# Mixing stage: convolution ahead of a score step, a new order for recurrence, compression and modulation, one exponential for the short steps

## The diff under test

The convolution on VectorE goes ahead of the scores of step 2 (the third step), the gates and the decay on ScalarE ahead of its exponentials, and the ratio ahead of the second half of an input projection. The recurrence on VectorE goes behind the scores of step 5. On TensorE the second half of the last input projection goes ahead of the turns of step 2, the compression ahead of the values of step 2, and pieces of modulation, the sum for the recurrent half's norm and its output projection are ordered anew. In steps 4 and 5 VectorE subtracts the maximum itself, ScalarE does one exponential for all eight heads, and VectorE sums the rows.

```diff
--- before.py
+++ after.py
@@ -687,30 +687,30 @@
             pe_gates(l)
             pe_in(l, 1, 0)
             pe_scores(l, 3)
+            pe_in(l, 1, 1)
             pe_turns(l, 2)
-            pe_in(l, 1, 1)
+            for n_ in range(2):
+                pe_compress(l, n_)
             pe_values(l, 2)
             pe_turns(l, 3)
-            for n_ in range(2):
-                pe_compress(l, n_)
+            pe_mod(6 * l)
             pe_values(l, 3)
-            pe_mod(6 * l)
             for n_ in range(2):
                 pe_compressed(l, n_)
             pe_mod(6 * l + 1)
             pe_scores(l, 4)
             pe_scores(l, 5)
             pe_mod(6 * l + 2)
+            pe_mod(6 * l + 3)
             pe_turns(l, 4)
-            pe_mod(6 * l + 3)
             pe_turns(l, 5)
+            pe_mod(6 * l + 4)
+            pe_lru_sum(l)
             pe_values(l, 4)
-            pe_mod(6 * l + 4)
             pe_values(l, 5)
             pe_mod(6 * l + 5)
-            pe_lru_sum(l)
+            pe_project_out(l, 0, 0, ylT, "yl", l)
             pe_mod_turn(6 * l + 5)
-            pe_project_out(l, 0, 0, ylT, "yl", l)
             for tk in range(2):
                 b, (s, n) = banks.take("yT", l, tk)
                 P.wait_ge(s, n)
@@ -765,12 +765,16 @@
                           bias[:, h0:h0 + per, :], MUL, ADD)
                     banks.back(V, "s", l, i, g, j0)
             V.red(st[:, 0:8], s_[:, :, 0:nk], MAX, neg=True)
+            if br == 0:
+                V.tt(s_[:, :, 0:nk], s_[:, :, 0:nk], bc(st[:, 0:8], 2, nk), ADD)
             V.mark("max", l, i)
 
         def dve_values(l, i):
             tk, br = its[i]
             st = sts[i]
             V.wait_ge(*at["exp", l, i])
+            if br == 0:
+                V.red(st[:, 8:16], sbuf[i % 2][:, :, 0:15], ADD)
             V.recip(st[:, 16:24], st[:, 8:16])
             V.tt(st[:, 24:32], st[:, 16:24], gates[:, tk, br:24:3], MUL)
             if br == 0 and tk == 0:
@@ -895,33 +899,33 @@
             dve_scores(l, 1)
             dve_branch_gates(l)
             dve_in(l, 0)
+            dve_conv(l)
             dve_scores(l, 2)
-            dve_conv(l)
             dve_values(l, 0)
             dve_values(l, 1)
+            dve_log_a(l)
             V.ts(mz, x3, ALPHA, None, MUL, None)
-            dve_log_a(l)
             dve_scores(l, 3)
+            dve_ratio(l)
             dve_in(l, 1)
-            dve_ratio(l)
             dve_values(l, 2)
-            dve_recur(l)
+            dve_mod(6 * l)
             dve_values(l, 3)
-            dve_mod(6 * l)
             dve_compressed(l)
             dve_mod(6 * l + 1)
             dve_scores(l, 4)
             dve_scores(l, 5)
+            dve_recur(l)
+            dve_mod(6 * l + 2)
             dve_lru_out(l)
-            dve_mod(6 * l + 2)
             dve_mod(6 * l + 3)
+            dve_mod(6 * l + 4)
             dve_values(l, 4)
-            dve_mod(6 * l + 4)
             dve_values(l, 5)
             V.mark("osum", l)
-            dve_mod(6 * l + 5)
             V.wait_ge(*at["lru rms", l])
             V.recip(ss[:, 2:4], ss[:, 0:2])
+            dve_mod(6 * l + 5)
             dve_mod_turn(6 * l + 5)
             for dh in range(2):
                 dve_add_out(l, 0, 2, 0, dh)
@@ -946,8 +950,11 @@
             s_, st = sbuf[i % 2], sts[i]
             nk = 15 if br == 0 else 128 * (tk + 1)
             A.wait_ge(*at["max", l, i])
-            for h in range(8):
-                A.act(s_[:, h, 0:nk], s_[:, h, 0:nk], ACT.Exp, bias=st[:, h:h + 1], acc=st[:, 8 + h:9 + h])
+            if br == 0:
+                A.act(s_[:, :, 0:nk], s_[:, :, 0:nk], ACT.Exp)
+            else:
+                for h in range(8):
+                    A.act(s_[:, h, 0:nk], s_[:, h, 0:nk], ACT.Exp, bias=st[:, h:h + 1], acc=st[:, 8 + h:9 + h])
             A.mark("exp", l, i)
 
         def act_turns(l, i):
@@ -1015,11 +1022,11 @@
             act_in(l, 0)
             act_turns(l, 0)
             act_turns(l, 1)
+            act_lru_gates(l)
+            act_decay(l)
             act_exps(l, 2)
-            act_lru_gates(l)
             act_in(l, 1)
             act_turns(l, 2)
-            act_decay(l)
             act_exps(l, 3)
             act_turns(l, 3)
             act_gelus(l)
```

## The program it belongs to

```python
h = x @ w_in[l] + b_in[l]
xc = causal_conv(lru_x, conv_w, width=4) + conv_b
r, i = sigmoid(xc @ wa + ba), sigmoid(xc @ wx + bx)      # 8 blocks of 64
log_a = -8 * r * softplus(-lam)
a = exp(log_a); u = sqrt(-expm1(2 * log_a)) * (i * xc)
h_t = a_t * h_{t-1} + u_t                                # scan over the tokens
y_lru = h * gelu(gate)
kc, vc = (gelu(flat(blocks + pos) @ w1 + b1) @ w2 + b2)  # 15 compressed blocks
for branch in (compressed, selected, window):            # 8 heads
    p = softmax(q @ k.T - slope * dist);  o += sigmoid(g) * (p @ v)
mix = concat(rms_norm(y_lru), rms_norm(o)) @ w_out
x = layer_norm(ALPHA * x + mix)
# for the second block, independent of x:
mod = silu(c) @ w_mod + b_mod                            # 12 pieces, 6 per layer here
```

## The kernel as it stood

| what | before |
|---|---|
| median of 3 executions | 3992.12 us (3991.05 to 3992.42) |
| the profiled execution, its span | 3994.03 us, 3992.2 us |
| TensorE (PE) busy | 3738.5 us, 94% |
| VectorE (DVE), ScalarE (ACT) busy | 1940.2 us, 1100.2 us |
| granted TensorE clock, mean | 0.97 |

### One profiled run, no edit

One profiled execution on the slowest core, in us unless ns is written; L12 is line 12 of the kernel. 1 busy time (PEld: TensorE's weight loads), 2 busy tenths in 40 slices (PEclk: granted clock), 3 DMA queues, 4 the chain that ended last, 5 costly groups with the idle time before them and its releaser, 6 DMA issues.

```text
span 3992.2 us, 58689 instructions
## 1 busy us (share of the span) xinstructions
PE 3738.5 (94%) x25080; PEld 2649.9 (66%) x25080; DVE 1940.2 (49%) x3526; ACT 1100.2 (28%) x1715; POOL 315.6 (8%) x205
## 2 busy tenths in 40 slices
PE   8999999999989999999999699898799999999998
PEld 6689889898876898898988465656653333333333
DVE  4585666768555856767685324445522111111111
ACT  2323244444523232444445112233210000000001
POOL 0013200000000132000000000111100000000000
PEclk9899999999988999999999899999889999999999
DMA  4535344444435343344444322111259999999996
GB/s 189 222 127 169 128 149 167 160 174 172 172 128 221 128 169 127 145 168 165 171 171 146 123 90 95 50 56 64 110 223 414 427 428 427 428 427 428 428 427 269
DMA packets 80748, 846.44 MB, mean 212 GB/s; under 512 B 8864, under 2 KB 11040, under 8 KB 12224
## 3 DMA queue, kind: packets, MB, share of 16 engines
q1 hardware_dynamic: 80480, 842.60, 53.9%
HBM read 841.52 MB, written 1.05 MB: 211 GB/s over the span
## 4 chain that ended last, share of the span: by engine, by line
PE 78%; DMA 12%; DVE 8%; ACT 2%; issue 1%; POOL 0%; DVEq 0%; ACTq 0%; SPq 0%
PE bank L85 77%; DMA ring<-in_w_gu_dram 11%; DVE arena L121 2%; PE bank L98 1%; ACT arena L111 1%; DVE arena L135 1%; DVE arena L189 1%; DVE arena L183 1%; DVE arena L153 0%; DVE arena L129 0%; DVE arena L195 0%; DVE arena L147 0%; DVE arena L165 0%; ACT L111 0%; DMA ring<-in_w_inA_dram 0%
## 5 line engine op out<-in xcount | busy, mean ns | idle before, releaser
L85 PE MATMUL bank<-arena 128*128 128x32 bf16 (+9 forms) x10060 | 983.0, 298 | 60.7 <-DVE arena L121 43.1
L85 PEld LDWEIGHTS bank<-arena 128*128 128x128 bf16 (+4 forms) x10060 | 558.7, 125 | 478.9 <-issue 343.7
L111 ACT ACTIVATE arena<-bank 128x256 f32<-128x256 f32 (+2 forms) x499 | 229.6, 460 | 1534.8 <-PE bank L85 1325.5
L121 DVE TENSOR_TENSOR arena<-arena 128x512 bf16<-128x512 bf16 (+5 forms) x894 | 557.1, 657 | 99.5 <-ACT arena L111 85.3
L85 PE MATMUL bank<-ring,arena 128*64 128x512 f32 (+1 forms) x1968 | 502.8, 595 | 40.6 <-DMA ring<-in_w_gu_dram 38.9
L85 PE MATMUL bank<-xT,ring 128*128 128x256 f32 x2016 | 463.1, 388 | 13.7 <-DMA ring<-in_w_inA_dram 11.5
L85 PE MATMUL bank<-xhi,uhi 128*128 128x256 f32 x1552 | 453.5, 292 | 14.5 <-DVE arena L127 8.7
L85 PE MATMUL bank<-xlo,uhi 128*128 128x256 f32 x1552 | 437.2, 282 | 0.0
L85 PE MATMUL bank<-xhi,ring_rounded 128*128 128x256 f32 x1552 | 435.0, 280 | 0.0
L85 PEld LDWEIGHTS bank<-xT,ring 128*128 128x128 f32 x2016 | 386.7, 195 | 67.0 <-issue 11.4
L85 PEld LDWEIGHTS bank<-ring,arena 128*64 128x64 f32 (+1 forms) x1968 | 170.4, 144 | 362.3 <-issue 280.3
(11 more groups left out here) (123 smaller groups left out, 2919.4 us busy)
## 6 DMA issues: line engine op xcount, KB each, us to landing
ring<-in_w_gu_dram SPq DMA_DIRECT2D x97, 2048.0 KB, 24.3
ring<-in_peer_u_dram SPq DMA_DIRECT2D x128, 1024.0 KB, 6.9
ring<-in_peer_v_dram SPq DMA_DIRECT2D x128, 1024.0 KB, 5.0
arena<-in_w_dn_dram SPq DMA_DIRECT2D x62, 2048.0 KB, 22.4
arena<-in_w_gu_dram SPq DMA_DIRECT2D x43, 2048.0 KB, 22.3
ring<-in_w_hg_dram SPq DMA_DIRECT2D x14, 2048.0 KB, 7.7
ring<-in_w_mod_dram SPq DMA_DIRECT2D x12, 2048.0 KB, 7.8
ring<-in_w_inA_dram SPq DMA_DIRECT2D x8, 2048.0 KB, 8.2
```

What stands on the lines that cost most here:

```text
L85: i = self.e.matmul(o, l, r, start=start, stop=stop)
L111: self.e.activation(o, i, f, scale=scale, **kw).then_inc(self.sem, 1)
L121: self.e.tensor_tensor(o, a, b, op).then_inc(self.sem, 1)
```

## A guess before measuring

TensorE bounds the mixing, slowed by two waits: 7.3 + 3 + 3.1 + 5.4 - 3.3 - 5 = 10.5 us a layer, twice 21 us, so 3971 us, range 3961 to 3981 us.

## Timing with the edit

Run time stayed within half a per cent, down by 0.23%.

| | before | after |
|---|---|---|
| median of 9 executions each | 3992.27 us (3987.45 to 3994.08) | 3983.0 us (3978.73 to 3985.23) |
| ratio | | 0.9977, 95% interval 0.9969 to 0.9986 |
| span of the profiled execution | 3992.2 us | 3981.3 us |
| TensorE busy | 3738.5 us | 3739.2 us |
| VectorE, ScalarE busy | 1940.2, 1100.2 us | 1938.2, 1088.2 us |

The change makes the kernel faster by 9.3 us, 0.23%. That is clear of noise and less than half of the 21 us forecast; the time lies 2 us above the range. TensorE is as busy as before, so waits and clock decide.

A forecast was written before the change was run, and what follows sets the result against it.

The forecast's parts named there:

- The gates: First TensorE gap, ahead of the gates: convolution starts 7.3 us sooner, wait shrinks to about 1 us, gates 3 us less.
- The exponentials of step 2, 14 us later, cost no wait: ScalarE's step 2 exponentials, delayed by the decay: no long wait, as TensorE has two half projections and a score step.
- The copy of modulation row 0 waits no longer: Second TensorE gap, ahead of a modulation row's turn: VectorE's copy no longer waits for the recurrence, 3.1 us less.
- 5.4 us of full clock regained behind it: Behind the row 0 gap: about 5.4 us less slow running in two modulation pieces and the compressed scores.
- A new gap of 3.3 us from the recurrence: Recurrence ahead of VectorE's copy of row 2, needed about 2.2 us after the scores end: TensorE waits some 3.3 us.
- 5 us of slow running behind it: TensorE behind the new gap at row 2: about 5 us lost; 3961 us in total if it does not come.
- The late order of modulation, sums and values: TensorE's order late in the mixing: the prediction gave it no term in its sum.
- One exponential for the short steps: Short steps: saves ScalarE 6 us off the critical path and gives VectorE four small operations; no term in the sum.

The follow-up runs named there:

- the convolution's part of the change alone: The kernel before with only convolution ahead of step 2's scores, logarithm, decay and ratio earlier, last half projection ahead of step 2's turns: 3977.15 us, ratio 0.9966.
- the two with the old order put back: Late order of before put back on TensorE and VectorE, in the changed kernel (3971.63 us) and in the kernel with both new waits out (3956.35 us).

## Review

### Why the prediction had the direction right and the size wrong

The forecast was 3971 us (3961 to 3981 us); the kernel takes 3983.0 us against 3992.27 us. The main cause of the outcome: the earlier convolution takes 10 us out of a wait and the gates in each of the two mixings, and the rest of the change gives more than half of that back, through a new wait for a PSUM bank (4.6 us in both mixings), a late recurrence (waits and clock of 6.7 us), and an order of small matmuls in which TensorE's clock falls (5.8 us). With all three put right, ScalarE's root moved earlier and the rest of the change kept, the kernel took 3956.35 us, 35.0 us under the kernel before.

- **The gates.** The prediction had the wait for the convolution 7.3 us shorter and the gates 3 us. Measured: 8.12 to 0.86 us and 6.46 to 3.72 us, in both mixings. Right.
- **The exponentials of step 2, 14 us later, cost no wait.** Right: the turns of step 2 never waited for them, covered by the two half projections and the scores that the prediction named. What it did not see is what the moved half projection leaves bare. With the convolution's part of the change alone, TensorE waited 1.54 us in each mixing for ScalarE's copies ahead of the values of step 2, and in the second another 1.37 us for the exponentials of step 3, and the kernel took 3977.15 us. In the changed kernel, where the compression stands at that place, neither wait is seen.
- **The copy of modulation row 0 waits no longer: 3.1 us.** Right, the wait is gone in both mixings.
- **5.4 us of full clock regained behind it, in two modulation pieces and the compressed scores.** This step failed. It took for granted that nothing else slows TensorE there. The compression's move makes the values of step 3 wait 2.30 us for the bank that the compression's small gelu gives back, behind a table load of 1.28 us and the large gelu. In the first mixing the clock fell behind that wait: the three stretches regained nothing, and the values took 7.05 us in place of 3.79. In the second it stayed full behind the wait, and only 4.3 us were regained, since modulation piece 2 still took 3.04 us in place of 1.96. In the kernels without either new wait that piece took 3.00 to 3.32 us, in four mixings: the full 5.4 us came in none. With ScalarE's gelus alone put ahead of its copies of step 3 the wait vanished and the kernel took 3972.02 us, 11.0 us less than the changed kernel. The prediction followed the data that each step needs, but not who inherits which bank.
- **A new gap of 3.3 us from the recurrence, with 5 us of slow running behind it.** The mechanism was right and the gap near: 1.86 us in the first mixing, 2.94 us in the second. Another 0.68 us in the first, ahead of row 3, is not the recurrence but the recurrent half's output. The slow running was too large: modulation piece 3 took 1.95 us in the first, where the clock had fallen before and came back here, and 3.64 us in the second, 1.7 us more than at full clock. With the recurrence put into VectorE's idle time behind the values of step 2, and the root earlier, the kernel with the gelus first went from 3972.02 to 3963.55 us.
- **The late order of modulation, sums and values.** The prediction put it at nothing, without a reason, and this is its second failed step. It costs 2.9 us of clock in each mixing: the values of steps 4 and 5 take 4.34 and 5.64 us in place of 3.98 for both, the last modulation piece 3.64 and 3.13 us in place of 1.95, and the first projection 0.9 and 0.1 us more. It also uncovers 0.8 to 1.1 us of wait ahead of rows 2 and 3. The old order put back into the kernel without both new waits gave 3956.35 in place of 3963.55 us.
- **One exponential for the short steps.** ScalarE's busy time fell by 12.0 us in all, for both mixings, with no row of TensorE's that shows a gain from it. It was not tried alone.

Added up over both mixings, 4.6 us of bank waits, 5.8 us of late clock and 9.9 us of clock not regained behind the bank waits (0.9 us in place of 10.8) make 20.3 us. Against that the waits ahead of rows 2 and 3 and the slow running behind them cost 6.7 us and not the 16.6 us forecast, 9.9 us less. What is left, 10.4 us, is most of the 12.0 us between forecast and measurement. That the slow running was overpriced brought the forecast nearer to the measured time, and that is luck.

### What to carry to other kernels

Where buffers are handed out in turn, moving one step changes who inherits which buffer: follow each moved step not only to its data but to the step that takes its bank a full round later, and to what gives it back. Fill idle time of a side engine with long operations, and keep short copies that TensorE waits for out from behind them. Here the late small matmuls with modulation pieces between them kept the full clock in seven of eight mixings, and the same ones back to back in none of six, so look at the granted clock of the stretch before you price an order as neutral.

### What the runs showed of the hardware

- The granted clock fell without an idle TensorE. In the stretch from 148 to 152 us of the changed kernel TensorE was busy for 4.00 of 4.00 us at a clock of 0.58. Ahead of it ran 16 turns of 15 columns, 64 modulation matmuls, 16 matmuls with one column and the first of 32 with 15 rows and 64 columns. With these small matmuls back to back it fell in all six mixings: in the changed kernel, in the one with ScalarE's gelus moved ahead, and in the one with both new waits out. With the old order, modulation pieces between them (the kernel before, the one with only the convolution's part of the change, and the two with the old order put back: eight mixings), it stayed full from the turn of row 3 on, but for one modulation piece of 3.52 us in one mixing of the kernel with only the convolution's part. Which of the narrow forms does it was not tried apart.
- It also fell earlier in the mixing, in the modulation piece behind the compressed scores, in every one of the eleven mixings in which those scores had run at full clock (2.48 us): the piece took 2.90 to 3.53 us in place of 1.96, with no wait ahead of it.
- Equal waits do not cost equally: behind 2.30 us the clock fell to 0.50 in one mixing and stayed at 1.00 in the other of the same execution, and behind 1.54 us the same 32 matmuls took 5.35 us in one mixing and 3.76 us in the other. A wait of 0.86 us ahead of the gates never let it fall, in any of twelve mixings.
